# Values and output gate projected as three fp32r products, with GpSimd splitting their weights

### What does this kernel compute?

```python
proj = x @ w_in[l]
mq, mk, mv, mo, mi, mf, aq, ak, av, iq, ik, iw = split(proj)
qk = silu(causal_conv(concat([mq, mk]), ml_conv_w[l], ml_conv_b[l]))
hm = head_norm(mlstm_chunkwise(mq_c, mk_c, mv, mi + ml_i_b[l], mf + ml_f_b[l]), ml_norm_g[l])
ml_out = sigmoid(mo) * hm
at_out = dsa_attention(aq_r, ak_r, av, iq_r, ik_r, iw)   # top 64 keys by the indexer's scores
x = layer_norm(ALPHA * x + concat([ml_out, at_out]) @ w_out[l], ...)
x = layer_norm(ALPHA * x + ffn, ...)                     # dense in layer 0, top 2 of 8 experts in layer 1
```

### What does the change do?

The four chunks of values and gate join the chunks that are split (14 per layer instead of 10). ScalarE makes their high parts at new places in its order, GpSimd their low parts. TensorE runs three fp32r products for them. The fp32 copy of x is left out except for the router. The split of the output projection's chunk 2 moves later on ScalarE and on VectorE. Three tensor_scalar operations on VectorE become scalar_tensor_tensor operations, one of which takes in the causal mask's addition.

```diff
@@ ring: when a slot of values or gate is free
-                add(by_k(m, 0, c0, c0 + CH, 4), (half_read[l], c + 1))
-                add(by_k(m, CH, c0, c0 + CH, 4), (vo_mm[l], 2 * (c + 1)))
+                for r0 in (0, CH):
+                    n_split += 1
+                    add(by_k(m, r0, c0, c0 + CH, 4), (lo_ok, n_split))
-        N_IN = 10
+        N_IN, V_IN, O_IN = 14, 10, 12
@@ gpsimd
+            pool.memset(negative[:], NEG).then_inc(neg_ok, 1)
...
+                run = in_run(l)
+                for i in range(V_IN, N_IN):
+                    pool.wait_ge(lo_ok, run.count(i))
+                    pool.wait_ge(hi_ok, run.count(i + 1))
+                    k, n = run.shapes[i]
+                    hi, lo = run.parts(i)
+                    pool.tensor_tensor(lo, run.raw(i)[:, 0:k * n].rearrange("p (k n) -> p k n", k=k), hi.bitcast(F32),
+                                       ALU.subtract).then_inc(lo_ok, 1)
@@ tensor: token_halves
-                    wait_chunk(pe, n + half)
-                    w = chunk_view(n + half)
+                    pe.wait_ge(lo_ok, run.count(n + half + 1))
                     for t in tiles:
-                        for j in range(4):
-                            i = mm(banks[t][:, :], xT[:, 4 * half + j, t * P:(t + 1) * P], w[:, j, :],
-                                   start=half == 0 and j == 0, stop=half == 1 and j == 3)
+                        i = product(banks[t][:, :], run, n + half,
+                                    lambda kk: [xs[:, m, 4 * half + kk, t * P:(t + 1) * P] for m in range(2)], 4,
+                                    slice(0, CH), half == 0, half == 1)
@@ scalar: x_evacuate
-                if stage != 1:
-                    evacuate(xT, xt_ready, XS_IN[stage // 2] if stage < 3 else None)
@@ scalar: attention
+                split_hi(run, V_IN)
                 q_or_k(l, 2)
+                split_hi(run, V_IN + 1)
                 for h in range(IDX_H):
...
                 for half in range(2):
-                    split_hi(out_run(l), half)
+                    split_hi(run, O_IN + half)
+                    if half:
+                        split_hi(out_run(l), 0)
                     act.wait_ge(conv_y[l], half + 1)
...
-                split_hi(out_run(l), 2)
+                split_hi(out_run(l), 1)
...
                 exponential(7)
+                split_hi(out_run(l), 2)
                 mix_hi(2)
@@ vector: conv, choose
-                            s = step(ts(qk[:, f], pre[:, f, 0:SEQ], w, feat[:, l, PC_B + f:PC_B + f + 1],
-                                        ALU.mult, ALU.add))
+                            bias = feat[:, l, PC_B + f:PC_B + f + 1].to_broadcast([P, SEQ])
+                            s = step(stt(qk[:, f], pre[:, f, 0:SEQ], w, bias, ALU.mult, ALU.add))
-                            i = ts(o, r, w, None, ALU.mult)
+                            i = stt(o, r, w, causal[:, part[t]], ALU.mult, ALU.add)
-                link(tt(iscore, iscore, causal, ALU.add))
-                link(ts(choice, left, TAKEN, NEG, ALU.not_equal, ALU.mult))
+                dve.wait_ge(neg_ok, 1)
+                link(stt(choice, left, TAKEN, negative[:].to_broadcast([P, 384]), ALU.not_equal, ALU.mult))
@@ vector: mlstm and softmax
+                dve.wait_ge(lo_ok, in_run(l).count(N_IN))
                 split_lo(out_run(l), 0)
...
                 s = mlstm_norm_end(l)
-                split_lo(out_run(l), 2)
                 masked(3)
...
                 transposed(7)
+                split_lo(out_run(l), 2)
                 mix_lo(l, 2)
```

More of the change, by code:

```diff
@@ L203, in build_program @@
         more = sb("more", [P, 1], I32)
+        negative = sb("negative", [P, 1])
         bank = [ctx.enter_context(nc.psum_tensor(f"bank{i}", [P, CH], F32)) for i in range(2)]
@@ L245, in build_program @@
         mtr_mm, op_mm = layer_sem("mtr_mm"), layer_sem("op_mm")
-        half_read = layer_sem("half_read")
         hi_ok, lo_ok, w_read = sem("hi_ok"), sem("lo_ok"), sem("w_read")
@@ L261, in build_program @@
         xg_hi, xg_lo = sem("xg_hi"), sem("xg_lo")
+        neg_ok = sem("neg_ok")
         def by_k(m, r0, c0, c1, k):
@@ L322, in chunk_view @@
             return slot_view(n % NSLOT, stream[n][1], stream[n][2])
-        def wait_chunk(eng, n):
-            eng.wait_ge(slot_full[n % NSLOT], 16 * (n // NSLOT + 1))
         XS_IN, XS_MIX, XS_DENSE = (0, 12), (4, 16), 8
@@ L536, in token_halves @@
             def token_halves(l, n, banks, done, halves=(0, 1), tiles=range(T)):
+                run = in_run(l)
                 for half in halves:
-                    wait_chunk(pe, n + half)
-                    w = chunk_view(n + half)
+                    pe.wait_ge(lo_ok, run.count(n + half + 1))
                     for t in tiles:
-                        for j in range(4):
-                            i = mm(banks[t][:, :], xT[:, 4 * half + j, t * P:(t + 1) * P], w[:, j, :],
-                                   start=half == 0 and j == 0, stop=half == 1 and j == 3)
-                        if half:
+                        i = product(banks[t][:, :], run, n + half,
+                                    lambda kk: [xs[:, m, 4 * half + kk, t * P:(t + 1) * P] for m in range(2)], 4,
+                                    slice(0, CH), half == 0, half == 1)
+                        if t == T - 1:
+                            i.then_inc(w_read, 1)
+                        elif half:
                             i.then_inc(done, 1)
-                    if not half:
-                        i.then_inc(half_read[l], 1)
             def product(o, run, i, a, k, cols, first, last):
@@ L582, in feature_pairs @@
                 for j in range(first, first + 2):
-                    i = N_IN - 4 + j
+                    i = V_IN - 4 + j
                     pe.wait_ge(lo_ok, run.count(i + 1))
@@ L602, in attention @@
                 pe.wait_ge(proj_ev[l], T)
-                pe.wait_ge(xt_ready, 4 * (l + 1))
                 for m in range(2):
@@ L657, in attention @@
                 pe.wait_ge(idx_ev[l], IDX_H)
-                token_halves(l, c0 + N_IN, bank[0:2], vo_mm[l])
+                token_halves(l, V_IN, bank[0:2], vo_mm[l])
                 pe.wait_ge(atr_ev[l], 3)
@@ L665, in attention @@
                         i.then_inc(mrow_mm[l], 1)
-                token_halves(l, c0 + N_IN + 2, bank[2:4], vo_mm[l], halves=(0,))
+                token_halves(l, O_IN, bank[2:4], vo_mm[l], halves=(0,))
                 pe.wait_ge(conv_ok[l], 2)
@@ L760, in o_half @@
                 def o_half(t):
-                    token_halves(l, c0 + N_IN + 2, bank[2:4], vo_mm[l], halves=(1,), tiles=(t,))
+                    token_halves(l, O_IN, bank[2:4], vo_mm[l], halves=(1,), tiles=(t,))
                 numerators(0)
@@ L889, in router @@
                 keep_clock(1, 2)
-                pe.wait_ge(xt_ready, 12)
+                pe.wait_ge(xt_ready, 4)
                 pe.wait_ge(in_rows, 48)
@@ L1046, in q_or_k @@
                 for j in range(first, first + 2):
-                    act.wait_ge(w_read, in_run(l).count(N_IN - 3 + j))
+                    act.wait_ge(w_read, in_run(l).count(V_IN - 3 + j))
                     copy(pre[:, 2 * j:2 * j + 2, CONV - 1:], bank[5 + j % 2][:, :].rearrange("p (f s) -> p f s", f=2)
@@ L1118, in attention @@
                 for t in range(T):
-                    act.wait_ge(vo_mm[l], t + 1)
+                    if t == 0:
+                        act.wait_ge(vo_mm[l], 1)
+                    else:
+                        act.wait_ge(w_read, run.count(V_IN + 2))
                     copy(v_tok[:, t], bank[t][:, :]).then_inc(v_ev[l], 1)
@@ L1148, in attention @@
                 for t in range(T):
-                    act.wait_ge(vo_mm[l], T + t + 1)
+                    if t == 0:
+                        act.wait_ge(vo_mm[l], 2)
+                    else:
+                        act.wait_ge(w_read, run.count(O_IN + 2))
                     fn(og[:, t, :], bank[2 + t][:, :], ACT.Sigmoid).then_inc(o_ev[l], 1)
```

### Where does the old version spend its time?

The page is one execution under the profiler, slowest core; times in us unless marked ns, Lnnn a source line. Parts: engine busy times, 40 slices in busy tenths (PEclk is TensorE's granted clock), DMA queues, the critical chain, the costliest instruction groups (busy, mean ns, idle before and its releaser), DMA issues.

```text
span 1514.2 us, 18850 instructions
## 1 busy us (share of the span) xinstructions
PE 1484.0 (98%) x7107; PEld 1228.4 (81%) x7107; DVE 1204.8 (80%) x1191; ACT 929.6 (61%) x777; POOL 22.8 (2%) x27
## 2 busy tenths in 40 slices
PE   9999999999999999999999999999999999999995
PEld 8868888888858888888878888888888888888884
DVE  4885644536785788898898899889889889889887
ACT  5443444325543477777777777767777777777773
POOL 1010000000000000000000000000000000000000
PEclk9999999999999999999999999999999999999998
DMA  9433555535324399999999999999999999999991
GB/s 337 179 124 110 195 187 182 191 115 195 112 98 149 115 344 369 368 357 376 352 334 371 366 354 367 381 328 348 365 370 364 369 348 346 364 373 361 372 370 65
DMA packets 171746, 430.47 MB, mean 284 GB/s; under 512 B 6752, under 2 KB 23264, under 8 KB 155392
## 3 DMA queue, kind: packets, MB, share of 16 engines
q1 hardware_dynamic: 170688, 423.29, 77.6%
q0 software_dynamic: 960, 5.86, 1.0%
HBM read 428.08 MB, written 1.05 MB: 283 GB/s over the span
## 4 chain that ended last, share of the span: by engine, by line
PE 91%; DVE 5%; issue 2%; DMA 1%; ACT 1%; SPq 0%; DVEq 0%; ACTq 0%
PE bank L557 25%; PE bank L559 25%; PE bank L558 25%; PE bank L544 4%; PE bank L835 2%; DMA ring<-w_in 1%; PE bank L914 1%; PE bank L591 1%; PE bank L592 1%; PE bank L593 1%; PE bank L927 1%; PE bank L517 1%; PE bank L699 1%; DVE work L1706 1%; DVE split L1316 1%
## 5 line engine op out<-in xcount | busy, mean ns | idle before, releaser
L1316 DVE TENSOR_TENSOR split<-ring,split 128x2048 fp32r<-128x2048 f32 (+1 forms) x397 | 900.5, 2274 | 209.9 <-ACT split L1043 209.4
L1043 ACT CAST split<-ring 128x2048 fp32r<-128x2048 f32 (+1 forms) x397 | 753.2, 1899 | 241.8 <-PE bank L559 233.6
L557 PE MATMUL bank<-split,xs 128*128 128x512 f32 (+3 forms) x1248 | 485.3, 389 | 7.4 <-DVE hs L1593 4.1
L559 PE MATMUL bank<-split,xs 128*128 128x512 f32 (+3 forms) x1248 | 478.1, 383 | 0.0
L558 PE MATMUL bank<-split,xs 128*128 128x512 f32 (+3 forms) x1248 | 477.4, 383 | 0.0
L557 PEld LDWEIGHTS bank<-split,xs 128*128 128x128 f32 x1248 | 236.0, 189 | 52.7 <-issue 5.8
L559 PEld LDWEIGHTS bank<-split,xs 128*128 128x128 f32 x1248 | 235.1, 188 | 44.8
L558 PEld LDWEIGHTS bank<-split,xs 128*128 128x128 f32 x1248 | 235.4, 189 | 41.4
L557 PE MATMUL bank<-split,hs 128*128 128x512 f32 x536 | 209.5, 391 | 1.4 <-DVE hs L1593 1.4
L559 PE MATMUL bank<-split,hs 128*128 128x512 f32 x536 | 208.6, 389 | 0.0
L558 PE MATMUL bank<-split,hs 128*128 128x512 f32 x536 | 208.6, 389 | 0.0
(11 more groups left out here) (208 smaller groups left out, 914.6 us busy)
## 6 DMA issues: line engine op xcount, KB each, us to landing
ring<-moe_gate SPq DMA_DIRECT2D x112, 1024.0 KB, 7.1
ring<-moe_up SPq DMA_DIRECT2D x112, 1024.0 KB, 7.3
ring<-moe_down SPq DMA_DIRECT2D x112, 1024.0 KB, 7.0
ring<-w_in SPq DMA_DIRECT2D x16, 1024.0 KB, 8.9
ring<-ffn_gate SPq DMA_DIRECT2D x11, 1024.0 KB, 5.1
ring<-ffn_up SPq DMA_DIRECT2D x11, 1024.0 KB, 5.2
ring<-ffn_down SPq DMA_DIRECT2D x11, 1024.0 KB, 5.0
ring<-w_out SPq DMA_DIRECT2D x8, 1024.0 KB, 4.8
```

The source lines that it names most:

```text
L557: mm(o, ah, hi[:, kk, cols], start=first and kk == 0, stop=False)
L559: r = mm(o, al, hi[:, kk, cols], start=False, stop=last and kk == k - 1)
L1043: copy(run.parts(i)[0], run.raw(i)[:, 0:k * n].rearrange("p (k n) -> p k n", k=k)).then_inc(hi_ok, 1)
L1316: tt(lo, run.raw(i)[:, 0:k * n].rearrange("p (k n) -> p k n", k=k), hi.bitcast(F32), ALU.subtract).then_inc(lo_ok, 1)
```

### How long did it take before?

| what | value |
|---|---|
| time, median of 3 runs | 1517.79 us (1517.65 to 1518.16) |
| the profiled execution's own time | 1515.99 us |
| its span in the profile | 1514.2 us |
| TensorE busy | 1484.0 us, 98% |
| VectorE busy | 1204.8 us, 80% |
| ScalarE busy | 929.6 us, 61% |
| GpSimd busy | 22.8 us, 2% |
| fp32 projections of values and gate (L544) | 56.5 us on TensorE |
| low parts of weights on VectorE (L1316) | 397 of mean 2274 ns |
| high parts of weights on ScalarE (L1043) | 397 of mean 1899 ns |
| chain that ended last | TensorE 91%, VectorE 5%; L544 4% |

### What did the forecast say?

TensorE, never resting around the change, was taken as the bound. About 12 us less work over both layers, mostly not reaching the end, was summed to about 1 us gained per layer, 2 us in all: 1515.8 us, range 1510.5 to 1520.0.

### Faster or slower?

Run time went up by 1.6%.

The changed kernel took 1540.24 us (median of 4 executions, 1538.15 to 1544.21), beside 1517.72 us for the kernel before (median of 4). The ratio is 1.0155, 95% interval 1.0137 to 1.0173: 22.5 us slower. The profiled execution took 1542.09 us, with a span of 1540.3 us against 1514.2 us and a mean granted TensorE clock of 0.983 against 0.994.

The account below looks back on a forecast made before the run.

Parts of the forecast that it names:

- GpSimd's work beside VectorE's two-input operations: Both attentions' low parts: GpSimd running beside VectorE's two-input operations was expected to slow them by about 0.7 us in all.
- masked scores: VectorE's step after top-k and convolution, at 88.98 us before, was expected to begin about 1.8 us later.
- The way to the other side: GpSimd needs 8 to 10 us per low part; TensorE or VectorE waits for gate's parts, 3 us per layer lost, about 1522 us.
- the estimated 5 us: GpSimd's time for one low part, taken from 1.27 us for 512 columns.
- 2.29 us gained: VectorE has one low part fewer, 2.29 us, ahead of the softmax whose copies TensorE waits for.
- the gate's second half: TensorE's eight fp32 matmuls, 7.06 us, become three fp32r products each; said to give back 1.6 us.
- An fp32r product: On TensorE, 0.23 us each, three 0.69 us, against about 0.88 us for one fp32 matmul; about 6 us less work per layer.
- Most of the gain was off the path: Values and the gate's first half save TensorE 4.6 us, but it then waits for the values' copies.
- the one high part more: ScalarE makes one more high part, mean 1.90 us, before the indexer's activations, so VectorE's top-k and convolution chain starts later.
- The new forms: VectorE's added scalar_tensor_tensors were expected to roughly pay for the causal add that they absorb.
- The small gain: About 1 us gained per layer, 2 us in all; chance of faster by over 0.2% put at 0.34.

### Why was the prediction wrong?

The prediction was 1515.8 us, a gain of about 2 us with a range of 1510.5 to 1520.0 us; the kernel took 1540.24 us, 22.5 us more than before. The main cause is that GpSimd's subtractions, four per layer, stop VectorE. An instruction of VectorE that meets one (here a scalar_tensor_tensor or a tensor_scalar with all its tensors in SBUF, the on-chip memory) stands until it is over: three per layer were lengthened from about 0.5 us to between 4.0 and 4.8 us, together 12.3 us in the first layer and 13.0 us in the second. With GpSimd's subtractions almost left out, and everything else as changed, the time fell from 1.55% to 0.19% above that of before.

**The step that failed.** The prediction took GpSimd's work beside VectorE's two-input operations to slow VectorE "by about 0.7 us in all". That sizes the overlap as a shared rate, a small share of the operations concerned. The trace of before had a subtraction that took 2.70 us instead of 2.29 us, which I read as such a slowdown. Its times say something else: it had begun while GpSimd's 1.27 us product had 0.56 us to run, and it was late by 0.41 us, most of that. In the same place a tensor_scalar of two columns took 0.57 us instead of 0.17 us and ended with GpSimd's operation. A rate is not likely to do that to a two-column instruction, a wait is. With an operation of 4.6 us on the other side, the term is up to 4.6 us for each meeting, three meetings a layer. The prediction had VectorE begin the masked scores (its first step behind choice and convolution, on which the attention then depends) about 1.8 us later; measured from the rotation of queries and keys they began 9.6 us later in the first layer and 10.3 us in the second. The Trainium skill, "SBUF — State Buffer", section "SBUF: two separate sides", says that the pair of ports which VectorE and GpSimd share is held by whichever starts first for its whole instruction and that the other fully blocks, also where VectorE has two inputs in SBUF and GpSimd's operation reads SBUF. The traces here agree: 4.72, 4.61 and 6.39 us where 0.56, 0.48 and 1.67 us stood without GpSimd.

**The way to the other side named the right engine and the wrong victim.** The prediction's strongest way to a loss had GpSimd too slow beside VectorE, at 8 to 10 us per low part, so that TensorE or VectorE would wait for the low parts and the time be about 1522 us. GpSimd kept its 4.6 to 4.8 us almost everywhere, close to the estimated 5 us. TensorE waited for VectorE's results through ScalarE, 13.7 us for the indexer's activations and 9.8 us for the values' copies, in both layers together.

**A term that was not in the sum: the clock.** TensorE had been busy without a pause through this stretch, and the prediction priced every later product at the full clock. Around and behind the second layer's waits of 6.2 and 4.9 us the granted clock was 0.93 and 0.89 in stretches where it had been 1.00 and 0.97, and products stood 0.43 us apart instead of 0.23 us. Filling the two waits with matmuls whose results nothing uses brought the clock there back to 1.00 and the ratio from 1.0155 to 1.0113, about 6.4 us. In the profiled executions the two attentions gave back 9.6 us and still lost 7.3 us each, with VectorE's long instructions nearly as long as in the changed kernel: that is about what the stops cost without most of the clock's fall.

**The sum itself.** The terms that the prediction names do not add up to what it states: 1.6 us and 2.29 us gained against 1.8 us lost are 2.1 us per layer, not 1 us. And the gate's second half gives back 7.06 less 8 x 0.69 us, 1.5 us. Neither decided the outcome.

**What held.** An fp32r product costs 0.23 us at the full clock, so three of them 0.69 us, against 0.88 us for one fp32 product. Most of the gain was off the path, as forecast: it came ahead of a wait for the copies of the values. The start of the choice was later by about 1.4 us, measured from the rotation of queries and keys with GpSimd's work almost left out (12.5 us instead of 11.1 us), where the one high part more had been put at 1.9 us. The new forms are roughly even: the convolution's four cost 1.67 us instead of 1.38 us, the choice's last 0.56 us instead of 0.36 us, and the causal add of 0.56 us is gone. With these forms put back as before, the kernel still took 1.0142 times the time of before.

**The small gain was not seen either.** Without most of GpSimd's work, the prediction's mechanism should have shown its 1 us per layer. That kernel took 0.19% more than before (interval 0.03 to 0.36%), about 3 us. From the rotation to the norm the first layer's attention was 0.65 us shorter, and from norm to norm the second was 1.0 us longer. TensorE finished its work earlier and then waited 1.6 and 3.2 us for the values' copies, besides 1.7 us per layer for the indexer's last activation, and in the second layer the score products behind the wait partly ran at half the clock (0.71 from 435 to 440 us). A shorter TensorE ahead of a wait that another engine sets bought nothing here. The 3 us themselves cannot be laid on the attentions: of the 6.0 us by which its profiled span exceeds that of before, 1.9 us lie ahead of the rotation and 5.2 us in the router and the experts.

**What stays open.** The dense part became 1.45 us shorter (202.13 to 200.68 us from norm to norm), and it was as long, within 0.01 us, in all four kernels of the experiments. The traces show where: from 310 to 340 us the kernel before ran at a granted clock of 0.94, and the changed kernel did the same work in 28.55 us at 1.00, while the rest of the part is equally long to 0.1 us. Why the clock fell there in the one profiled execution of the kernel before was not tested. Nor was a version in which VectorE makes the low parts itself.

### What carries over to other kernels?

Before work is moved to an idle GpSimd, look at what VectorE does at that time: each meeting with a tensor_tensor, scalar_tensor_tensor or tensor_scalar on SBUF tensors can cost up to the whole length of GpSimd's operation, so the price is at most the number of meetings times that length (12.3 and 13.0 us per layer here, for three meetings with operations of 4.6 us), less what VectorE had to spare. A long operation belongs beside MAX8, MATCH_REPLACE8 or a pause. In a trace such a wait is not shown as idle time but as a longer instruction, so compare the duration of one shape in two places. Where TensorE comes to wait, add to the sum that its clock may fall in the pause.

### What did the runs show of the hardware?

- The wait is counted as the instruction's own time. From 400 to 450 us of the changed kernel VectorE was busy for 49.23 us of 50, though it stood for some 13 us of them.
- MATCH_REPLACE8 of 128x128 and 128x256 kept its 0.28 and 0.41 us beside a GpSimd subtraction of 4.6 us, and pairs of MAX8 their 0.61 us, in the changed kernel and in the one with a single whole subtraction.
- An operation of VectorE with one tensor in SBUF and one in PSUM, TensorE's result memory, was not held either: in the kernel before, the masked maximum of the attention scores (L1516, 128x128 and 128x256) took 0.28 and 0.41 us beside GpSimd's product, at 108.4 and at 453.2 us, and 0.29 and 0.42 us at 94.4 us, without it.
- A tensor_scalar with one SBUF tensor operand waited as well: two of 128x128 and 128x256 took 4.78 us beside a subtraction, in the kernel with the old forms put back, against 0.55 us before the change.
- The wait goes both ways. In the first layer of the changed kernel GpSimd's second operation began at 63.73 us while eleven scalar_tensor_tensors ran (60.8 to 65.3 us, unhindered); it was 5.88 us long instead of 4.6 us, and only the instruction behind them, one that had to wait for an earlier result, was held, for 4.60 us.
- GpSimd's fp32 subtraction of 128x2048 takes 4.58 to 4.78 us unhindered, where VectorE's takes 2.27 us. The Trainium skill, "GPSIMD Engine Reference", section "Engine selection", gives about twice VectorE's time for two-input operations, and these rows agree.
